# More and smaller key/value buffers in early attention tiles, work shared with ScalarE, and FFN down weights in three buffers

### What is the reference?

```python
for l in range(2):
    sh1, sc1, g1, sh2, sc2, g2 = split(silu(c) @ w_ada[l] + b_ada[l], 6)
    h = x * (1 + sc1) + sh1
    if l == 0:
        gb, gc, v = split(h @ w_in, 3)
        y = (gb * causal_conv3(gc * v)) @ w_out
    else:
        k, v, F = shared_kv(x, c)              # F: cumulative log forget gate
        # per head: logits = q.k/8 + F[t] - F[s], s <= t
        y = softmax(logits) @ v @ w_o          # q = h @ w_q
    x = layer_norm(alpha * x + g1 * y)
    h = x * (1 + sc2) + sh2
    y = (silu(h @ w_gate) * (h @ w_up)) @ w_down
    x = layer_norm(alpha * x + g2 * y)
```

### What was edited?

Attention: tile 0 has six small key and value buffers instead of three; in tiles 1 to 3 the three large buffers are used as six halves. Their loads are counted on one semaphore for keys and values together. The queries of tiles 1 to 3 are copied out of PSUM half by VectorE and half by ScalarE. For the norm after tiles 0 and 1, ScalarE takes the squares and the last scaling. In the last tile the slots for the projection of the tile before are spread over more groups. Loads at the start of attention are issued in another order.

FFN: the down weights lie in three buffers of 8, 8 and 6 chunks; in FFN 0 pieces 4 to 7 are loaded after the last transposes of the convolution, ahead of gate and up pieces 7 to 21. FFN 0's residual tile lies elsewhere, and FFN 1's first residual tile is loaded one step sooner.

Key/value stage: ScalarE and VectorE prepare the next tile's input after the key copies of a tile instead of at its head.

The diff, without the changes of addresses and of counters that follow from these:

```diff
             for n in range(4):
                 load_down(0, n)
+            pool.wait_ge(xT, 8 * NT)
+            for n in range(4, 8):
+                load_down(0, n)
             pool.wait_ge(bcv, 24 * NT)
             for n in range(7, 22):
                 if n == 19:
                     pool.wait_ge(yc, 8 * NT)
                 load_gate_up(0, n)
-            for n in range(4, 11):
-                if n == 4:
-                    pool.wait_ge(c_a_out[0], 16 * 3)
-                if n == 8:
-                    pool.wait_ge(c_a_out[1], 16 * 3)
+            pool.wait_ge(c_a_out[1], 16 * 3)
+            for n in range(8, 11):
                 load_down(0, n)
...
             store(NT - 2)
+            sp.wait_ge(c_a_out[0], 16 * 3)
+            sp.wait_ge(c_h_out, 16 * 2)
+            yield
             store(NT - 1)
...
-    Wd = [at("f%d_Wd" % l, (146, 92)[l], [128, NFC, D], BF16) for l in range(2)]
+    Wd = [[at("f%d_Wd%d" % (l, i), ((146, 92, 178), (92, 108, 124))[l][i], [128, (8, 8, 6)[i], D], BF16) for i in range(3)]
+          for l in range(2)]
...
             ends = before[3]()
             next(ends)
             load_h(0)
+            next(ends)
+            sp.dma_start(out=flat(AX), in_=ax_in[0]).then_inc(a_ld, 16)
             if not final:
-                sp.dma_start(out=flat(AX), in_=ax_in[0]).then_inc(a_ld, 16)
-            next(ends)
+                next(ends)
             load_h(1)
-            if final:
-                sp.dma_start(out=flat(AX), in_=ax_in[0]).then_inc(a_ld, 16)
...
         def act_tile(c):
-            if c + 1 < NT:
-                act_hkv(c + 1)
             act.wait_ge(f_s, c + 1)
...
+            if c + 1 < NT:
+                act_hkv(c + 1)
             for n in range(0, 8, 2):
...
+        def heads(g):
+
+            if g < NH:
+                return KB0[g % 6], VB0[g % 6], kv0_in[g % 6], 32 * (g // 6 + 1)
+            if g in HALF:
+                s = (g - NH) % 6
+                return (KB[s // 2][:, s % 2 * (S // 2):(s % 2 + 1) * (S // 2)],
+                        VB[s // 2][:, s % 2 * (S // 256):(s % 2 + 1) * (S // 256), :], kvh_in[s], 32 * ((g - NH) // 6 + 1))
+            s = (g - 4 * NH) % 3
+            return KB[s], VB[s], kv_in[s], 32 * ((g - 4 * NH) // 3 + 1)
...
             if c == 0:
-                return 1 + k * (NH * NG[0] - 4) // 64
+                return 4 + k * (NH * NG[0] - 6) // 64
...
             if c + 2 == NT:
-                return base[c + 1] + 8 + k * (NH * NG[c + 1] - 80) // 80 + (24 if k >= 72 else 0)
+                return base[c + 1] + 8 + k * (NH * NG[c + 1] - 40) // 80 + (20 if k >= 72 else 0)
...
         def act_front(c):
-            yield from ()
+            for pr in range(KC if c in (1, 2, 3) else 0):
+                yield from until(at_q(c - 1, 8 * pr + 7))
+                act.wait_ge(q_s, 8 * c + pr + 1)
+                if c == 1 and pr == 0:
+                    act.wait_ge(q_one, 2)
+                act.activation(out=QTs[c % 2][0:64, 2 * pr + 1, :], in_=sbank(("q", c, pr))[64:128, :], func=AF.Copy,
+                               scale=0.125).then_inc(q_act, 1)
...
         def act_back(c):
+            for m in range(KC if c < 2 else 0):
+                yield from until(at_y(c, 71) + 3 + m * STEP[c + 1])
+                act.wait_ge(cen, C0[c] + m + 1)
+                act.activation(out=H4[:, m, :], in_=AX[:, m, :], func=AF.Square).then_inc(sq_s, 1)
...
+            for m in range(KC if c < 2 else 0):
+                yield from until(at_y(c, 79) + 7 + m * STEP[c + 1])
+                act.wait_ge(h4_s, 8 * c + m + 1)
+                act.activation(out=AX[:, m, :], in_=AX[:, m, :], func=AF.Identity, scale=pvec(6)[:, m:m + 1],
+                               bias=pvec(7)[:, m:m + 1]).then_inc(lno, 1)
...
             load_hq(0)
-            load_hq(1)
             pool.wait_ge(ax_stored, 16 * NT)
             pool.memset(QTs[0][64:68, :, :], 1.0).then_inc(q_one, 1)
             load_row(0)
-            pool.dma_start(out=flat(AX), in_=AXS[1][0]).then_inc(a_ld, 16)
             for i in range(3):
                 pool.wait_ge(v_stored[i], 16 * ((4 * NT - i + 2) // 3))
+            load_hq(1)
             pool.memset(QTs[1][64:68, :, :], 1.0).then_inc(q_one, 1)
+            pool.dma_start(out=flat(AX), in_=AXS[1][0]).then_inc(a_ld, 16)
```

More of the change, by code:

```diff
@@ L201, in build, with load_first_keys, load_first_values @@
     wo_s = sem("a_wo")
[L202 to L212, removed]
+    KB0 = [at("KBs%d" % i, 8 + i, [68, TT], BF16) for i in range(6)]
+    VB0 = [at("VBs%d" % i, 44 + i, [128, TT // 128, 128], BF16) for i in range(6)]
+    kv0_in = [sem("kv0in%d" % i) for i in range(6)]
+    def load_first_keys(h):
+        sp.dma_start(out=KB0[h % 6][:, :], in_=KSd[h, :, 0:TT]).then_inc(kv0_in[h % 6], 16)
+    def load_first_values(h):
+        sp.dma_start(out=VB0[h % 6][:, :, :], in_=VSd[h, :, 0:TT // 128, :]).then_inc(kv0_in[h % 6], 16)
     Wq = at("Wq", 28, [128, KC, D], BF16)
@@ L687, in load_down @@
     def load_down(l, n):
-        load_w(("dn", l, n), Wd[l][:, 2 * n:2 * n + 2, :],
+        load_w(("dn", l, n), Wd[l][n // 4][:, 2 * n % 8:2 * n % 8 + 2, :],
                w_down[l][n * 256:(n + 1) * 256, :].rearrange("(f p) n -> p f n", p=128))
@@ L701, in stage_ffn @@
         q = "f%d_" % l
-        AX = at(q + "AX", (92, 160)[l], [128, KC, TT], F32)
+        AX = at(q + "AX", (162, 160)[l], [128, KC, TT], F32)
         Hs = [at(q + "H%d" % i, ((108, 116), (184, 176))[l][i], [128, KC, TT], BF16) for i in range(2)]
@@ L828, in pe_down @@
                         wait_w(pe, ("dn", l, f // 2))
-                    ins = pe.matmul(rbank(("fd", l, t, m))[:, :], Wd[l][:, f, m * 128:(m + 1) * 128], Gt[:, f, :],
+                    ins = pe.matmul(rbank(("fd", l, t, m))[:, :], Wd[l][f // 8][:, f % 8, m * 128:(m + 1) * 128], Gt[:, f, :],
                                     start=(f == 0), stop=(f == NFC - 1))
@@ L1099, in stage_kv @@
         Wv = at("Wv", 60, [128, KC, D], BF16)
-        AXs = [at("AXk%d" % i, (0, 160)[i], [128, KC, TT], F32) for i in range(2)]
+        AXs = [at("AXk%d" % i, (0, 92)[i], [128, KC, TT], F32) for i in range(2)]
         HKVs = [at("HKV%d" % i, (16, 76)[i], [128, KC, TT], BF16) for i in range(2)]
-        HQs = [at("HQk%d" % i, (176, 108)[i], [128, KC, TT], BF16) for i in range(2)]
+        HQs = [at("HQk%d" % i, (184, 108)[i], [128, KC, TT], BF16) for i in range(2)]
         KTs = [at("KT%d" % i, (84, 136)[i], [128, KC, TT], BF16) for i in range(2)]
@@ L1107, in stage_kv @@
         NR = at("NR", 202, [NH, TT], F32)
-        ONE16 = at("ONE16", 184, [NH, TT], F32)
+        ONE16 = at("ONE16", 192, [NH, TT], F32)
         FB4 = at("FB4", 24, [NH, 4, TT], BF16)
@@ L1281, in dve_tile @@
                 dve.memset(FB4[:, 0, :], -1.0).then_inc(init_s, 1)
-            if c + 1 < NT:
-                dve_hkv(c + 1)
             dve_hq(c)
@@ L1293, in dve_tile @@
                 dve.tensor_copy(out=KTs[c % 2][:, pr, :], in_=rbank(("kk", c, pr))[:, :]).then_inc(kev_dve, 1)
+            if c + 1 < NT:
+                dve_hkv(c + 1)
             for n in range(1, 8, 2):
@@ L1344, in sp_prog @@
                         sp.wait_ge(v_out[i], (32, 16, 16)[i])
-                    for h in range(3):
-                        load_first_heads(h)
+                    for h in range(6):
+                        load_first_keys(h)
                 if c + 2 < NT:
@@ L1357, in sp_prog @@
                                  in_=KTs[c % 2][a * 64:(a + 1) * 64, :, :]).then_inc(k_out[c % 2], 16)
+                if c == NT - 1:
+                    sp.wait_ge(k_s, 8 * NT)
+                    for h in range(6):
+                        load_first_values(h)
                 for s_ in range(4):
@@ L1410, in stage_attn @@
         mn_s = sem("a_mn")
+        q_act = sem("a_qact")
+        sq_s = sem("a_sq")
+        h4_s = sem("a_h4")
+        kv_in = [sem("kvin%d" % i) for i in range(3)]
+        kvh_in = [sem("kvhin%d" % i) for i in range(6)]
+        HALF = range(NH, 4 * NH)
         cen = sem("a_cen")
@@ L1441, in stage_attn, with reader_before @@
         VALUE, TURN = 2, 5
+        def heads(g):
[7 more added lines that the diff above has]
+            return KB[s], VB[s], kv_in[s], 32 * ((g - 4 * NH) // 3 + 1)
+        def reader_before(g):
+            if g < NH:
+                return g - 6
+            if g in HALF:
+                return g - 6 if g - 6 in HALF else -1
+            if g < 4 * NH + 3:
+                return max(b for b in HALF if (b - NH) % 6 // 2 == g - 4 * NH)
+            return g - 3
         def locate(i):
@@ L1453, in ends_pair @@
             return ends_head(i) and locate(i)[1] % 2 == 1
+        C0 = [8 * min(c, 2) + 16 * max(c - 2, 0) for c in range(NT)]
         def at_slot(c, s):
@@ L1510, in pe_wait_bank @@
             if kind == "q":
-                pe.wait_ge(q_ev, 16 * c + 2 * n + 2)
+                wait_q(c, 2 * n + 1)
             elif kind == "tr":
```

(42 more changed lines are left out.)

### Where does the old version spend its time?

One profiled execution on the slowest core, in us unless ns is written; L12 is line 12 of the kernel. 1 busy time (PEld: TensorE's weight loads), 2 busy tenths in 40 slices (PEclk: granted clock), 3 DMA queues, 4 the chain that ended last, 5 costly groups with the idle time before them and its releaser, 6 DMA issues.

```text
span 4100.1 us, 69672 instructions; the slowest of 8 cores (4065.6 to 4100.1 us)
## 1 busy us (share of the span) xinstructions
PE 3833.5 (93%) x25196; PEld 1928.5 (47%) x25196; DVE 1827.7 (45%) x3137; ACT 1825.6 (45%) x2371; POOL 234.1 (6%) x357
## 2 busy tenths in 40 slices
PE   5799998999999998998789999999899999999997
PEld 3344443444444443445445555555554444444443
DVE  5666662555455544434544242222123533444443
ACT  1355544211112223425678899999982122222212
POOL 1000001000001001010000000000001000000000
PEclk8899999999999999999899999999979999999998
DMA  9543149222333219873444553537746111110011
GB/s 208 167 105 103 52 137 189 72 81 90 97 98 103 91 63 198 234 195 95 137 146 108 155 171 106 160 100 186 161 135 83 64 50 52 52 52 28 35 42 62
DMA packets 231416, 457.59 MB, mean 112 GB/s; under 512 B 78128, under 2 KB 167536, under 8 KB 214640
## 3 DMA queue, kind: packets, MB, share of 16 engines
q1 hardware_dynamic: 123248, 291.96, 23.4%
q0 software_dynamic: 107840, 161.18, 18.2%
HBM read 386.57 MB, written 117.96 MB: 123 GB/s over the span
## 4 chain that ended last, share of the span: by engine, by line
PE 74%; ACT 11%; DMA 7%; DVE 4%; issue 3%; ACTq 0%; POOL 0%; another core or an unknown queue 0%; SPq 0%; DVEq 0%; POOLq 0%
PE pair L808 29%; PE pair L829 14%; ACT PT L1651 10%; PE pair L1579 8%; PE pair L407 6%; PE pair L1599 3%; PE pair L426 3%; PE pair L1171 2%; PE pair L1182 2%; PE pair L1544 2%; PE pair L1531 1%; DMA Wout<-conv_w_out 1%; DMA KB<-ksd 1%; DMA vsd<-VST 1%; DMA Win<-conv_w_in 1%
## 5 line engine op out<-in xcount | busy, mean ns | idle before, releaser
L808 PE MATMUL pair<-f_H,f_W 128*128 128x512 bf16 x5632 | 1231.1, 379 | 0.0
L1651 ACT ACTIVATE PT<-pair 128x1024 bf16<-128x1024 f32 (+1 forms) x1152 | 1039.8, 951 | 208.5 <-PE pair L1579 116.1
L808 PEld LDWEIGHTS pair<-f_H,f_W 128*128 128x128 bf16 x5632 | 551.5, 98 | 658.8 <-issue 2.0
L877 ACT ACTIVATE f_SL<-pair 128x512 f32<-128x512 f32 x352 | 210.2, 597 | 1331.5 <-PE pair L808 1330.3
L1579 PE MATMUL pair<-QT,KB 68*128 68x512 bf16 x2240 | 678.7, 379 | 80.2 <-ACT PT L1651 57.1
L829 PE MATMUL pair<-f_G,f_Wd 128*128 128x512 bf16 x2816 | 617.6, 382 | 15.6 <-DMA f_Wd<-w_down 11.5
L1599 PEld LDWEIGHTS pair<-VB,PT 128*128 128x128 bf16 x8288 | 410.6, 100 | 242.9 <-issue 65.1
L939 DVE TENSOR_TENSOR f_G<-pair,f_SL 128x512 bf16<-128x512 f32 x352 | 242.8, 690 | 534.0 <-PE pair L808 453.9
L1599 PE MATMUL pair<-VB,PT 128*128 128x65 bf16 x8288 | 452.7, 197 | 2.7 <-issue 2.2
L829 PEld LDWEIGHTS pair<-f_G,f_Wd 128*128 128x128 bf16 x2816 | 276.6, 98 | 352.3 <-issue 26.0
L407 PE MATMUL pair<-H,Win 128*128 128x512 bf16 x1536 | 336.2, 380 | 9.1 <-DMA Win<-conv_w_in 9.1
(11 more groups left out here) (165 smaller groups left out, 3183.3 us busy)
## 6 DMA issues: line engine op xcount, KB each, us to landing
f_AX<-axs SPq DMA_DIRECT2D x16, 2048.0 KB, 10.5
mstg<-w_ada SPq DMA_DIRECT2D x48, 512.0 KB, 6.7
mring<-w_ada POOLq DMA_DIRECT2D x96, 256.0 KB, 3.0
XT<-x SPq DMA_DIRECT2D x8, 2048.0 KB, 16.6
axs<-AX SPq DMA_DIRECT2D x8, 2048.0 KB, 7.3
f_H<-hs SPq DMA_DIRECT2D x16, 1024.0 KB, 5.1
axs<-f_AX SPq DMA_DIRECT2D x8, 2048.0 KB, 7.0
AXk<-axs SPq DMA_DIRECT2D x8, 2048.0 KB, 11.0
```

The lines of the kernel that those rows point to most:

```text
L808: ins = pe.matmul(rbank(key)[:, :], W1[l][:, f // 2 * 2 + k, kc, (f % 2) * 128:(f % 2) * 128 + 128], h[:, kc, :], start=(kc == 0), stop=(k ...
L877: act.activation(out=SL[n % 2][:, :], in_=rbank(("fg", l, t, f))[:, :], func=AF.Silu).then_inc(sl_s, 1)
L1651: act.activation(out=PT[i % 4][:, 0:width(c, k)], in_=pairs[i % 2][:, 0:width(c, k)], func=AF.Exp).then_inc(exp_s, 1)
```

### What were the times without the change?

| | before |
|---|---|
| runs, us | 4087.97, 4376.52, 4507.11 (median 4376.52) |
| the profiled execution, us | 4101.8 |
| span of its slowest core, us (cores 4065.6 to 4100.1) | 4100.1 |
| TensorE busy, us | 3833.5 (93%) |
| VectorE busy, us | 1827.7 (45%) |
| ScalarE busy, us | 1825.6 (45%) |
| DMA, mean | 112 GB/s |
| chain that ended last | PE 74%, ACT 11%, DMA 7%, DVE 4%, issue 3% |

### What was predicted before the run?

The prediction took TensorE to bound the kernel, busy 93% of the span. Its terms, 10 + 7 + 35 + 8 + 3 = 63 us off 4088 to 4102 us, gave about 4032 us, range 3985 to 4085.

### What happened to the run time?

Run time stayed within half a per cent, down by 0.49%.

The kernel after the change takes 4070.64 us (median of its runs) against 4093.51 us for the kernel before, timed in the same rounds; the ratio is 0.9951, with a 95% interval of 0.9931 to 0.997. So the change makes the kernel about 20 us faster, where 63 us were forecast.

A forecast was written before the change was run, and what follows sets the result against it.

The forecast's parts named there:

- the early attention tiles: Early attention: six key buffers and work given to ScalarE attack TensorE's waits; 35 us with first tile and clock.
- The last tile: Last attention tile: spreading the previous tile's projection over more steps ends the filler later and keeps the clock; perhaps 8 us.
- FFN 0's down weights: First FFN's down projection: four of eleven weight pieces asked for earlier against an 11.5 us wait; 10 us back, clock included.
- Key/value stage: Key/value stage: ScalarE prepares the next tile after its key copies, against an 8.0 us forget-gate wait; about 7 us.
- FFN 1's earlier residual load: Second FFN: loading its residual earlier gives a few us, entered in the sum as 3 us.
- The feared other side: Last tile: thinner filler halves the clock, losing 50 us or more; with delayed exponentials 4180 us; chance of slower 0.06.

### Why was the prediction too large?

The forecast was a gain of 63 us, in a sum of five terms; about 20 us came. The direction was right, and the waits that were named did go. Two steps failed. The largest term, 35 us for the early attention tiles, was mis-sized: it gave 17.0 us in the first profile of the kernel after and 22.5 us in the second, because the work given to ScalarE ended TensorE's waits for VectorE but made it wait longer for exponentials. And a loss behind it had no term: one semaphore for keys and values held the scores of tiles 4 and 5 up, and with it split the kernel took 4050.1 us instead of 4065.6 us. Without that loss the gain would have been 32 to 36 us, so most of the shortfall lies in the forecast's own terms.

- **No term in the forecast: one semaphore for keys and values, 15.5 us of the kernel's time.** Before, the score product waited for a head's keys and the value product, two groups later, for its values. The change counts both loads on one semaphore, so the first score waits for the values too. At the start of a tile the values are late. The chain of waits after the change, in order of time (start us, us, what), at the fourth head of tile 4:

```profile
2233.72 0.08 PE pair L1642 x2
2233.86 0.27 SPq L1835
2234.17 21.73 DMA VB<-vsd
```

  The load, of 640 KB, took 21.7 us to land. Loads as late as that are not new. In the kernel before (minimum, median and longest of tile 4's value loads on its slowest core) they landed after

```profile
DMA to landing us min/median/max: 7.8/8.6/24.6
```

  and TensorE waited 0.3 us for values there and 2.2 us for keys. What is new is that the score product waits for them. From 2225 to 2258 us the core's DMA was 0.90 busy at 273 GB/s, with the store and the load of the residual tile, the store of H and the load of the next queries, 6.2 MB on GpSimd's queue; from 2300 to 2375 us it was 0.48 busy at 107 GB/s. TensorE waits 4.6 us there and 5.7 us at the next tile, and each wait takes the clock down for a while (us; busy time of TensorE, its weight loads, VectorE, ScalarE and GpSimd; granted clock, DMA share, GB/s):

```profile
2420.00:2460.00 40.00, 32.79 (x363) 19.09 (x361) 6.12 (x14) 30.46 (x35) 0.00 (x0) 0.91 0.43 117
```

  Tiles 4 and 5 together went from 348.7 to 359.6 us, and to 354.1 us in the second profile (mean of the cores). With a semaphore each for keys and values in tiles 4 to 7, and nothing else altered, they took 348.1 us, and the kernel 4050.1 us (4045.8 to 4056.1) against 4065.6 us (4057.9 to 4075.4) for the kernel after, timed in the same rounds. One earlier run with the semaphores split took 4067.3 us, so that the cause is shown and its size less surely. The forecast gave the new semaphore no price. In tiles 0 to 3, where keys and values share one too, no run split it; the scores of tile 0 wait 4.6 us for values there, and waited 7.7 us for keys before.

  That transfers of several queues hold each other up is also what the Trainium skill states ("DMA: Bandwidth & Descriptors", Issuing engines are not separate DMA queues): DMAs of all issuing engines run on the same 16 engines and interleave. The trace agrees, with 21.7 us for a load of 640 KB while GpSimd's queue moved 6.2 MB, against a median of 8.6 us in the kernel before.

- **Early attention tiles, forecast 35 us, measured 17.0 us in tiles 0 to 3 (22.5 us in the second profile).** This is the term that was mis-sized. TensorE's waits from the start of tile 1 to the end of tile 3 (us in total, times, longest us; "ACT PT" are exponentials, "DVE" is VectorE's work, KB the key buffers), before (a middle core, 1903 to 2247 us) and then after (the slowest, 1889 to 2222 us):

```profile
PE pair L1608 <- DVE OK L1687: 11.2, 3, 5.7
PE pair L1579 <- ACT PT L1651: 5.7, 22, 0.6
PE pair L1579 <- DMA KB<-ksd: 5.4, 1, 5.4
PE pair L1608 <- DVE QT L1706: 4.2, 2, 3.6
PE pair L1559 <- DVE OT L1694: 3.3, 1, 3.3
```

```profile
PE pair L1626 <- ACT PT L1694: 17.3, 36, 1.4
PE pair L1651 <- DVE AXa L1775: 5.5, 1, 5.5
PE pair L1609 <- ACT H L1710: 2.1, 2, 1.1
```

  All waits of that stretch, the short ones included, add up to 34 us before and 28 us after. The waits on VectorE and on key buffers did go, some 26 us of them. But exponentials, which stand in order behind ScalarE's new work, cost 11.6 us more, and a new wait of 5.5 us came. With all of ScalarE's new work put back on VectorE, the waits turn round (slowest core, the same stretch):

```profile
PE pair L1651 <- DVE OK L1745: 11.2, 3, 5.7
PE pair L1626 <- ACT PT L1694: 8.0, 28, 0.6
```

  In the mean of the cores, tiles 1 to 3 have 6.3 us of waits for exponentials before, 16.3 us after, and 6.0 us with that work put back. The forecast took what is idle for what can be had, and looked at the busy share of ScalarE (63 to 70%) rather than at what its queue does to the exponentials. With it put back, tiles 1 to 3 took 337.3 us, between the 343.8 us before and the 332.1 and 327.6 us in the two profiles after, while the whole time hardly moved (ratio to the kernel before 0.9963, against 0.9951 and 0.9947 in two timings of the kernel after). So in these three tiles the work moved to ScalarE is worth 5 to 10 us, and what else was changed there about 6 us; the wait for key buffers, 6.4 us in the mean before, stayed away with that work put back.

- **The last tile, forecast 8 us, measured 11.6 us gained and 8.4 us lost behind it.** The last tile went from 263.9 to 252.3 us, and the mean clock in it from 0.89 to 0.98. A longer spread of the output projection holds the clock up: with the old spread put back, the tile took 259.1 us at 0.93. That is 7 of the 12 us; where the others come from, no run shows. But with the new spread the norm that follows the projection now ends after attention does. The chain at that place (start us, us, what):

```profile
3056.30 0.51 PE pair L1642 x10
...
3063.71 8.12 DMA axs<-AXa
...
3072.37 10.69 DMA AXa<-axs
3083.29 0.76 DVE AXa L1775
3084.19 3.57 PE pair L1591 x8
```

  The residual tile has one buffer: it must be stored (8.1 us) and the next one loaded (10.7 us) before the first eviction of the last tile's projection can run, and TensorE waits 6.9 us for the bank. With the old spread put back, the stretch behind the tile took 62.4 us, and the two together 321.5 us against 323.1 us with the new one. The spread is worth nothing net. The forecast had the gain and not its price.

- **FFN 0's down weights, forecast 10 us, measured about 3 us.** The wait moved from the down product (11.5 us before) to the gate and up products (16.6 us after): the first tile's gate and up took 86.0 us instead of 72.6, and the stretch of its down product 115.7 us instead of 132.2. The DMA queues were full there: from 600 to 700 us they were over 100% busy before and after (1.15 and 1.16 in the stretch view). With the four pieces asked for late again, the two stretches took 201.3 us against 201.7 and 198.8 us in the two profiles of the kernel after, so the order is worth 0 to 2.5 us there. The 3 us would then come from the rest of the change (FFN 0's down weights in three buffers, its residual tile elsewhere), which no run took alone.

- **Key/value stage, forecast 7 us, measured 7.4 us, but mostly elsewhere: luck.** The wait behind the forget gate (8.0 us) is gone, and the first tile of the stage went from 41.3 to 30.0 us (mean of the cores). But the second went from 40.4 to 50.7 us, because TensorE waits there for the last square of FFN 0's norm (1600 to 1650 us, slowest core before and after):

```profile
PE pair L853 <- ACT f_H L886: 2.1, 1, 2.1
```

```profile
PE pair L857 <- ACT f_H L890: 11.6, 1, 11.6
```

  The chain of waits behind it (start us, us, what) is a store:

```profile
1577.51 48.05 DMA ksd<-FB
```

  The forget gate's one buffer must be stored before VectorE can fill it again. The store took 48.0 us, with the DMA queues over 100% busy (1.16 in the stretch view), and VectorE's input to the square stands in order behind that. Before, the later start of the second tile hid the store. So the eight tiles together gained 1.1 us (2.3 us in the second profile). The other 6.3 us came between the last value product and the first exponential, 21.7 us before and 15.4 us after: there VectorE's copies of the queries stand behind a store of values that landed after 16.3 us before and after 8.2 us now. The change also orders loads anew at that place; no run took either part alone.

- **FFN 1's earlier residual load, forecast 3 us, measured about 2 us.** The load had held up the first eviction of FFN 1's down product, and TensorE behind it; the wait is gone on the slowest core after. On the slowest core before it was

```profile
PE pair L829 <- DVE f_AX L971: 4.1, 1, 4.1
```

  The rest of FFN 1's first tile is 2.0 us shorter in the mean of the cores. This step held; no run took it alone.

- **The feared other side**, a thinner filler that loses the clock through the whole last tile, did not come: the clock was 0.95 to 1.00 on the eight cores there. The 4180 us given for it were an estimate that the forecast did not add up from terms.

The range (3985 to 4085 us) held the time; the size of the gain was wrong by a factor of three.

### What carries over to other kernels?

When two loads are put on one semaphore, the first reader of either waits for both: price the slack that the later reader had, at the place where transfers are densest. An idle share is a ceiling, not a gain: list the waits of the stretch, and ask for each who will end last once it is gone, and what stands in order behind the work that is moved. When filler work is spread longer, follow its last step to the buffer that it frees. When a stage gains what was forecast, look whether the gain lies in the tile that the change touches.

### What was not expected of the hardware?

- A wait of TensorE of 4 to 6 us cost about one and a half times its length. On the slowest core after, waits of 10.3 us for values in tiles 4 and 5 went with 362 us for the two tiles; with the semaphores split, cores without such a wait took 347 us. The clock pays the rest: in the stretch from 2420 to 2460 us above, with a wait of 5.7 us in it, its mean was 0.91. The Trainium skill ("TensorE: Matmul & The Clock Gate", Part 1) says that the clock is gated by how busy the engine has been; the rows agree, with 32.8 us busy in the 40 us at 0.91, and 37.1 and 37.5 us in the stretches before and behind it, both at 1.00.
- In the profiles before and after, the granted clock is 1.0 or 0.5 and nothing between. In two profiles of the experiments single cores were also granted 0.81, for up to 162 us in all. With the semaphores split in the first of two runs, two cores of one die had it in FFN 0 (one of them, columns as in the stretch line above):

```profile
700.00:855.00 155.00, 155.00 (x600) 65.54 (x599) 65.06 (x101) 23.23 (x35) 11.83 (x22) 0.81 0.29 84
```

  Both lost 25 us there (141.6 and 141.7 us for a stretch that took 116.5 us on most of the others). What brings this level on, no run shows.
- A core's losses at collided transfers are uneven: in one execution of the kernel after, eight cores with the same program took from 348 to 365 us for tiles 4 and 5. The metric takes the slowest core, so a wait that hits some cores only still sets the time: the split of the semaphore was worth 6.0 us in the mean core's two tiles (354.1 to 348.1 us) of the profiles and 15.5 us in the kernel's time. The whole change looks the same way: timed together, it took 25.8 us off the mean core (4068.7 to 4042.9 us, medians) and 16.4 us off the slowest (4082.0 to 4065.6 us); with the semaphores split, 31.7 and 31.9 us.
